# First B weights in halves, key pages gathered earlier, and the own C units moved ahead of the V units

## What was changed

Six things change together. (1) The first two B weight tiles are loaded and split in halves of four k rows; their order among the x tiles changes, the first x tile is split in two pieces, the second B unit runs beside the first with no lag, and 18 matmuls of zeros are made in place of 14. (2) On ScalarE and VectorE the splits of B 2 and B 3 and the first convolution come ahead of steps of the softplus of dt. (3) GpSimd issues the last key pages during B 3, and writes the cumulative sum after them. (4) The turning of B 2 and B 3 comes later, and with it all that lies in the first K unit. (5) The decode logits use PSUM bank 5 in place of bank 3, so the wait for them lies inside the second K unit. (6) The four C units come between K 1 and V 0; the turning of the decode output and of the first values moves into slot 0. Cut to its core:

```diff
-U_V = U_K + 2
-U_C = U_V + 2
-U_SLOT = U_C + GROUPS
+U_C = U_K + 2
+U_V = U_C + GROUPS
+U_SLOT = U_V + 2
...
-LAG = 3
-ZEROS = 14
+FIRST = KT // 2
+XHALF = 514
+ZEROS = 18
...
@@ block.sync
             sp.dma_start(wdt, wdt_in).then_inc(s_w[0], 16)
-            load(U_B)
+            load_half(0, 0)
             for k in range(KT):
-                if k == LAG + 1:
-                    load(U_B + 1)
+                if 1 <= k <= 2:
+                    load_half(k - 1, 1)
                 sp.dma_start(xin[k], x_in[:, k, :]).then_inc(s_x[k], 16)
+                if k == 0:
+                    load_half(1, 0)
...
@@ block.tensor
-            for k in range(KT + LAG):
...
+            def second(k):
+
+                pe.wait_ge(s_wl, 2 + 2 * (k >= FIRST))
+                for n in range(3):
+                    op = k_step(U_B + 1, 0, k, n)
+                return op
+
+            for k in range(KT):
+                pe.wait_ge(s_x[k], 16)
+                op = dt_step(k)
+                if k == KT - 1:
+                    op.then_inc(s_unit, 1)
+                pe.wait_ge(s_wl, 1 + 2 * (k >= FIRST))
+                for n in range(3):
+                    pe.wait_ge(s_xl, k + 2 if k or n else 1)
+                    op = k_step(U_B, 3, k, n)
+                if k == KT - 1:
+                    op.then_inc(s_unit, 1)
+                elif k < KT - 2:
+                    second(k)
+            second(KT - 2)
+            second(KT - 1).then_inc(s_unit, 1)
...
                 own_tokens(U_Q + n, PS[:, 3 + n % 3, 0:W])
-                if n == 1:
+                if n == 3:
                     turn_b(2)
-                if n == KT - 2:
-                    turn_b(3)
...
             def between_keys(i):
                 if i == 1:
+                    turn_b(3)
+                elif i == 5:
                     turn_dt()
-                elif i % 2 == 1 and 3 <= i < 19:
-                    turn_keys(i // 2 - 1)
-                    if i == 13:
+                elif i % 2 == 0 and 6 <= i < 22:
+                    turn_keys(i // 2 - 3)
+                    if i == 16:
                         key_logits(0)
-                elif i == 21:
+                elif i == 23:
                     key_logits(1)
 
             all_tokens(U_K, 0, [between_keys])
-            pe.wait_ge(s_zev, 2)
-            all_tokens(U_K + 1, 3)
+            all_tokens(U_K + 1, 3, [lambda i: pe.wait_ge(s_zev, 2) if i == 2 * KT - 1 else None])
+            for n in range(GROUPS):
+                if n >= 2:
+                    pe.wait_ge(s_rawc, n - 1)
+                own_tokens(U_C + n, PS[:, 6 + n % 2, 0:CW], 4)
             pe.wait_ge(s_kv, 1)
...
@@ block.scalar
-            split_w(U_B)
+            split_half(0, 0)
             for k in range(KT):
+                if 1 <= k <= 2:
+                    split_half(k - 1, 1)
                 split_x(k)
-                if k == LAG:
-                    split_w(U_B + 1)
+                if k == 0:
+                    split_half(1, 0)
...
@@ block.gpsimd
-            pool.wait_ge(s_dt, 11)
-            pool.dma_start(cum_scr, dtu[:, 0:OWN]).then_inc(s_cumw, 16)
             for n in range(2):
                 pool.wait_ge(s_piece, n + 1)
                 key_pages(1 + n)
...
             for n in range(2):
                 pool.wait_ge(s_piece, n + 3)
-                key_pages(4 + n)
-            pool.wait_ge(s_unit, U_B + 4)
-            key_pages(6)
+                key_pages(4 + 2 * n)
+                key_pages(5 + 2 * n)
+            pool.wait_ge(s_dt, 11)
+            pool.dma_start(cum_scr, dtu[:, 0:OWN]).then_inc(s_cumw, 16)
             keep_tail(3, 19)
-            key_pages(7)
```

More of the change, by code:

```diff
@@ L230, in build @@
         xdt = cut(work, 4096, 2, 128)
-        rawc = cut(work, 0, GROUPS, RAWC + 1)
-        accc = cut(work, 1024, GROUPS, ACCC)
+        rawc = cut(work, 1024, GROUPS, RAWC + 1)
+        accc = cut(work, 1024 + GROUPS * (RAWC + 1), GROUPS, ACCC)
         wdT = cut(work, 2048, BLOCKS, 128)
@@ L255, in build @@
         s_xh, s_xl, s_wh, s_wl = sem("s_xh"), sem("s_xl"), sem("s_wh"), sem("s_wl")
+        s_wa = [sem("s_wa0"), sem("s_wa1")]
         s_ptab, s_pidx = sem("s_ptab"), sem("s_pidx")
@@ L319, in loaded, with halves @@
             return s_w[place[u]], 16 * loads[u]
+        def halves(i):
+            return i + 1 + min(i + 1, 2)
         def evacuated(o):
@@ L335, in load @@
                 if old in SPLIT and place[u] < RING:
-                    sp.wait_ge(s_wl, SPLIT.index(old) + 1)
+                    sp.wait_ge(s_wl, halves(SPLIT.index(old)))
                 elif old is not None:
@@ L339, in load, with load_half @@
                 sp.dma_start(tile_at(u).rearrange("p k n -> p (k n)"), w_in[u - 1]).then_inc(s_w[place[u]], 16)
+            def load_half(n, half):
+                lo, hi = FIRST * half, FIRST * half + FIRST
+                u = U_B + n
+                sp.dma_start(tile_at(u)[:, lo:hi, :].rearrange("p k n -> p (k n)"),
+                             w_in[u - 1][:, 128 * lo:128 * hi]).then_inc(s_w[place[u]] if half else s_wa[n], 16)
             sp.dma_start(wdt, wdt_in).then_inc(s_w[0], 16)
-            load(U_B)
+            load_half(0, 0)
             for k in range(KT):
-                if k == LAG + 1:
-                    load(U_B + 1)
+                if 1 <= k <= 2:
+                    load_half(k - 1, 1)
                 sp.dma_start(xin[k], x_in[:, k, :]).then_inc(s_x[k], 16)
+                if k == 0:
+                    load_half(1, 0)
             sp.dma_start(headp[:, :], headp_in).then_inc(s_par, 16)
@@ L392, in all_tokens @@
             def all_tokens(u, b0, between=(), pages=False):
-                pe.wait_ge(s_wl, SPLIT.index(u) + 1)
+                pe.wait_ge(s_wl, halves(SPLIT.index(u)))
                 for n in range(3):
@@ L513, in key_logits @@
                 for jb in range(BLOCKS):
-                    op = mm(PS[ROWS * jb:ROWS * jb + ROWS, 3, :], qbd[:, c, :], kst[c][:, jb, :], start=(c == 0),
+                    op = mm(PS[ROWS * jb:ROWS * jb + ROWS, 5, :], qbd[:, c, :], kst[c][:, jb, :], start=(c == 0),
                             stop=(c == 1))
@@ L538, in between_values @@
                     pe.wait_ge(s_dd, 2)
+                    pe.wait_ge(s_rawc, GROUPS)
                     mm(PS[:, 7, 0:1], later[:, 0:128], ld[:, 0:1], start=True, stop=True).then_inc(s_off, 1)
@@ L555, in _, with turn_decode, turn_values @@
             op.then_inc(s_od, 1)
[L556 to L569, removed]
+            def turn_decode():
+                pe.wait_ge(s_odv, 1)
+                for c in range(2):
+                    op = mm(PS[:, 7, 256 + 16 * c:272 + 16 * c], odv[:, 128 * c:128 * c + 128],
+                            later[:, 128:128 + SB_HEADS], start=True, stop=True)
+                op.then_inc(s_odt, 1)
+            def turn_values():
+                pe.wait_ge(s_odc, 4)
+                pe.wait_ge(s_kv, 3)
+                turn_tokens(vT[:, 0, :], 6).then_inc(s_vtr, 1)
             Y, PV, SIN, SOWN = (PS[:, 7, 128 * n:128 * n + 128] for n in range(4))
@@ L666, in _ @@
                 own_tokens(u, PS[:, z_bank(t), 0:W])
+                if t == 0:
+                    turn_decode()
                 if t >= 2:
@@ L673, in between @@
                     if t == 0:
+                        if i == 3:
+                            turn_values()
                         if i == KT - 1:
@@ L698, in _ @@
                     pe.wait_ge(s_raw, GROUPS + t)
-                else:
-                    pe.wait_ge(s_rawc, GROUPS)
                 all_tokens(u + 1, 0, [between])
@@ L795, in split_x @@
                 act.wait_ge(s_x[k], 16)
-                nc.scalar.copy(xh[:, k, :], xin[k]).then_inc(s_xh, 1)
+                for lo, hi in ((0, XHALF), (XHALF, NT)) if k == 0 else ((0, NT),):
+                    nc.scalar.copy(xh[:, k, lo:hi], xin[k][:, lo:hi]).then_inc(s_xh, 1)
             def keep_raw(i, ct, b0):
@@ L816, in keep_all, with split_half @@
             def keep_all(n, dst, b0):
-                act.wait_ge(s_unit, U_K + n + 1)
+                act.wait_ge(s_unit, U_K + n + 1 if n < 2 else U_V + n - 1)
                 nc.scalar.copy(dst.rearrange("p (a b) -> p a b", a=3), PS[:, b0:b0 + 3, 0:NPIECE]).then_inc(s_kv, 1)
-            split_w(U_B)
+            def split_half(n, half):
+                act.wait_ge(s_w[place[U_B + n]] if half else s_wa[n], 16)
+                rows = slice(FIRST * half, FIRST * half + FIRST)
+                nc.scalar.copy(wh[:, n, rows, :], tile_at(U_B + n)[:, rows, :]).then_inc(s_wh, 1)
+            split_half(0, 0)
             for k in range(KT):
+                if 1 <= k <= 2:
+                    split_half(k - 1, 1)
                 split_x(k)
-                if k == LAG:
-                    split_w(U_B + 1)
+                if k == 0:
+                    split_half(1, 0)
             act.preload_act_table_set("natural_log_exp_and_others")
@@ L828, in _ @@
```

(59 more changed lines are left out.)

## What the kernel has to compute

```python
proj = x @ w_in                                    # 1024 prompt tokens, 8 decode tokens
z, xbc, dt, q, k, v, gates = jnp.split(proj, IN_SPLITS, axis=-1)
xbc, conv_state = causal_dwconv(xbc, conv_prev, conv_w, conv_b)      # 4 taps, silu
xs, bm, cm = jnp.split(xbc, [D_INNER, D_INNER + SSM_GROUPS * D_STATE], axis=-1)
dt = jax.nn.softplus(dt + dt_bias)
y, h_last = ssd_scan(xs_h, dt, a, bm, cm, h0)      # y_off = C h_in, y_diag = (C B^T) x
# decode: 2048 past keys and values in pages of 128, found by a page table
k_past, v_past = gather_pages(cache_k, page_table), gather_pages(cache_v, page_table)
z = (q . k) * d ** -0.5 + bias;  A = sigmoid(z) * prod(1 - sigmoid(z_later));  o = A @ v
```

## Where the time went without the edit

| what | value |
|---|---|
| time, median of 3 runs | 704.54 us (698.74 to 705.96) |
| profiled execution: its time | 701.08 us |
| profiled execution: span of the slowest core (core 3) | 699.2 us |
| spans of cores 0 to 3 | 688.3, 691.4, 693.0, 699.2 us |
| spans of cores 4 to 7 | 683.4, 682.2, 680.6, 681.3 us |
| TensorE (PE) busy | 670.8 us, 96% |
| VectorE (DVE), ScalarE (ACT), GpSimd (POOL) busy | 359.7, 302.6, 238.9 us |
| mean granted clock of TensorE, core 3 and core 7 | 0.974, 0.992 |
| mean DMA rate | 147 GB/s |

### Its profile

How to read it: one execution, slowest core, us unless ns; L and a number is a source line. 1 busy time by engine, 2 the same in 40 slices (tenths; PEclk the granted TensorE clock), 3 DMA queues, 4 the chain that set the end, 5 groups by cost and what they waited for, 6 DMA issues and landing times.

```text
span 699.2 us, 12711 instructions; the slowest of 8 cores (680.6 to 699.2 us)
## 1 busy us (share of the span) xinstructions
PE 670.8 (96%) x5236; PEld 639.1 (91%) x5236; DVE 359.7 (51%) x550; ACT 302.6 (43%) x527; POOL 238.9 (34%) x328
## 2 busy tenths in 40 slices
PE   6999988699999999999999999999999999999995
PEld 4889887599989999999999999999999999999995
DVE  3377643014688788788878888777102023000013
ACT  4363313103577777667666677764310023110001
POOL 0026306301236554456554655445210122220011
PEclk8999979699999999999999999999999999999998
DMA  8643743104322222222122222225999988988920
GB/s 221 216 136 92 215 132 97 55 31 111 98 72 80 81 80 67 77 80 70 34 74 80 81 80 80 69 77 155 319 342 315 309 290 262 301 299 294 299 75 31
DMA packets 36265, 102.65 MB, mean 147 GB/s; under 512 B 4944, under 2 KB 12656, under 8 KB 36208
## 3 DMA queue, kind: packets, MB, share of 16 engines
q1 hardware_dynamic: 27184, 92.37, 41.5%
q0 software_dynamic: 2112, 5.27, 2.6%
q10 hardware_dynamic: 6912, 4.20, 2.1%
HBM read 98.83 MB, written 2.99 MB: 146 GB/s over the span
## 4 chain that ended last, share of the span: by engine, by line
PE 85%; DVE 6%; DMA 3%; ACT 3%; issue 2%; SPq 0%; DVEq 0%
PE PS L714 29%; PE PS L382 13%; PE PS L383 11%; PE PS L384 11%; PE PS L421 4%; PE PS L427 4%; PE PS L634 4%; DMA ring<-w 2%; PE PS L620 2%; PE PS L603 2%; DMA work<-x 1%; ACT work L784 1%; DVE xs L1131 1%; DVE wl L1108 1%; PE PS L583 1%
## 5 line engine op out<-in xcount | busy, mean ns | idle before, releaser
L382 PE MATMUL PS<-xh,wh 128*128 128x342 f32 x576 | 194.6, 338 | 7.2 <-DVE wl L1108 3.8
L383 PE MATMUL PS<-xl,wh 128*128 128x342 f32 x576 | 187.1, 325 | 5.1 <-issue 5.1
L384 PE MATMUL PS<-xh,wl 128*128 128x342 f32 x576 | 186.8, 324 | 1.2 <-issue 1.2
L784 ACT ACTIVATE work<-work 128x1024 f32<-128x1024 f32 (+5 forms) x82 | 77.3, 945 | 139.4 <-DVE work L1322 71.9
L382 PEld LDWEIGHTS PS<-xh,wh 128*128 128x128 f32 x576 | 110.9, 193 | 22.4 <-issue 20.5
L383 PEld LDWEIGHTS PS<-xl,wh 128*128 128x128 f32 x576 | 111.2, 193 | 4.1 <-issue 4.1
L384 PEld LDWEIGHTS PS<-xh,wl 128*128 128x128 f32 x576 | 111.1, 193 | 3.8 <-issue 3.8
L1131 DVE SCALAR_TENSOR_TENSOR xs<-raw,convp_sb,xs 128x1028 f32<-128x1028 f32 x60 | 82.8, 1380 | 2.1
L1481 DVE SCALAR_TENSOR_TENSOR work<-work,PS 128x129 f32<-128x129 f32 x8 | 2.3, 290 | 100.7 <-PE PS L714 100.7
L421 PE MATMUL PS<-xo,ring 128*128 128x129 f32 (+1 forms) x448 | 54.0, 275 | 0.2 <-issue 0.2
L421 PEld LDWEIGHTS PS<-xo,ring 128*128 128x128 f32 x448 | 52.0, 191 | 0.7 <-issue 0.7
(11 more groups left out here) (229 smaller groups left out, 1136.9 us busy)
## 6 DMA issues: line engine op xcount, KB each, us to landing
ring<-w SPq DMA_DIRECT2D x92, 512.0 KB, 5.6
late<-w SPq DMA_DIRECT2D x72, 512.0 KB, 5.7
work<-x SPq DMA_DIRECT2D x4, 513.0 KB, 10.8
big<-x SPq DMA_DIRECT2D x4, 513.0 KB, 13.8
big<-cum_scr ACTq DMA_DIRECT2D x16, 128.0 KB, 3.0
kT_v<-h ACTq DMA_DIRECT2D x16, 64.0 KB, 2.5
hl<-hlast POOLq DMA_DIRECT2D x16, 64.0 KB, 4.1
hd<-kT_v ACTq DMA_DIRECT2D x16, 64.0 KB, 2.8
```

The source lines that it names most:

```text
L382: mm(out, w_hi, hi, start=start, stop=False)
L383: mm(out, w_hi, lo, start=False, stop=False)
L384: return mm(out, w_lo, hi, start=False, stop=stop)
L784: return nc.scalar.activation(out, in_, f, **kw)
```

## Forecast, written ahead of the run

TensorE, 96% busy, was taken as the bound, so gains come from its idle stretches and low clock on the slowest core: 2 + 1 + 0.8 + 2 + 4 = 9.8 us, less a little, giving 695.5 us; range 688 to 702.5 us.

## Measured

Change in run time: -0.45%.

The changed kernel takes 695.32 us (median of 22 executions) where the kernel before took 699.75 us in 22 executions run beside it; the ratio is 0.9955, 95% interval 0.9934 to 0.9975, so 3.1 us of 698 us (by the interval, 1.7 to 4.6 us). The ratio compares only executions in which neither die was slowed by a lower granted clock, so it isn't the ratio of the two medians. The profiled execution took 695.50 us, its slowest core (core 5) 693.5 us.

What follows compares the result with a forecast made beforehand.

Steps and rivals of the forecast that it cites:

- The first B pass about 2 us earlier, with no new wait behind it: At the start: less loaded ahead of the first x tile and a smaller split let TensorE begin about 2 us earlier.
- the 1 us of the earlier weight split: At 44.56 us: splitting weights earlier removes a TensorE wait of 1.03 us, counted as 1 us.
- 0.8 us from turning B 2 later: At 74.36 us: turning B 2 later removes a TensorE wait of 0.81 us, counted as 0.8 us.
- 2 us at the entry to the first K unit, by less load on the DMA: Before the first K unit: key pages gathered earlier remove most of TensorE's 2.47 us wait for weights, about 2 us.
- 4 us of clock behind it: After the K entry: clock of 0.66 over 14 us loses 4.8 us; without the long wait, say 4 us returns.
- The other bank for the decode logits brings nothing: Decode logits: the other PSUM bank removes a wait that cost nothing, counted as 0.
- Moving the C units costs nothing: C units moved ahead of V: only reorders equal work on an engine busy on both sides, counted as 0.
- The prediction's strongest way to end slower: Between K and V: TensorE stands some microseconds, then half clock for 14 us, giving 712 us; slower by over 1% 0.06.
- The stretch of gaps from 118 to 140 us stays: From 118 to 140 us: 7.9 us idle at clock 0.69, ended by nothing the profile shows, taken to stay.

## Afterwards

### Why the prediction was right on the time, and its sum wrong

The prediction said 695.5 us, a gain of 9.8 us less a little on 704.54 us. The time was 695.32 us, but the gain only 3.1 us (ratio 0.9955). That the number was met is luck: the 704.54 us, a median of 3, was high by 4.8 us (22 executions gave 699.75 us), and the sum was too large by 6.7 us. Two things make up the 6.7 us. With the move of the C units alone undone the kernel gained 6.1 us (ratio 0.9913), so that move, taken as 0, took back 2.9 us, about half of what the rest brought. The other 3.7 us are the 0.8 us that did not come, and terms that were read from the slowest core of one profile and that other cores had less of; that part is argued from the rows below and not shown by a run.

- **The first B pass about 2 us earlier, with no new wait behind it.** It came 1.5 us earlier on the slowest core (11.88 against 13.35 us). More came from the clock, which the sum left out: in the first 18 us it was granted at 0.81 to 0.83 before and at 1.00 on seven of eight cores after, so a pass of the first unit took 0.32 us and not 0.49. That no new wait would come was wrong: one of 0.6 to 1.8 us for the second x tile took some back on every core. In all, with the 1 us of the earlier weight split, the Q units began 3.9 us earlier on the slowest core (65.61 against 69.47 us) where 3 us were forecast; the size was somewhat low, and a part of it came by the clock and not by the steps named.
- **0.8 us from turning B 2 later: wrong.** The wait of 0.81 us in the Q units was replaced by one of 1.50 us, on all eight cores. ScalarE runs the third convolution's silu and the copy of the fourth B unit ahead of its first copy of a Q unit, as it did before. With the turning out of the way TensorE came to the fourth Q unit sooner, and that unit needs the bank of the first.
- **2 us at the entry to the first K unit, by less load on the DMA.** The wait shrank from 2.47 to 1.45 us and the weights landed in 6.97 us, not 7.99: half the size on the profiled slowest core. The wait is gone on five cores and 0.98 to 1.63 us on the other three, but seven of the eight cores had only 0.75 to 1.87 us of it to lose.
- **4 us of clock behind it.** The granted clock from 90 to 104 us rose from 0.66 to 1.00, on the core that was slowest before. But cores 0, 1, 6 and 7 had 1.00 there already and core 5 0.88, so most cores had little or nothing of the 4 us to gain.
- **The other bank for the decode logits brings nothing.** It removed a wait of 0.33 us between the two K units that all eight cores had before: TensorE was busy 39.67 of the 40 us from 100 to 140 us on cores 4 to 7 before, and all 40.00 on cores 0 to 3 after.
- **Moving the C units costs nothing: the step that failed.** It was argued that this only reorders equal work on a busy TensorE. Slot 0 is the first of the 16 slots of z, x, scan and attention. Up to it the sum held on the slowest core: the profiled slowest core began slot 0 at 161.10 us after and at 171.38 us before, 10.3 us earlier (about 1 us of it work put off into the slot). Then slot 0 took 23.0 us where it had taken 18.4 us, and of the 10.3 us only 5.6 us were left. The main cause is VectorE's list: the split of slot 0's x weights, the C convolutions and the value copies all stand behind the copies of the decode output. Before, TensorE had the four C units (some 8 us) to work on while VectorE did them; now it waits for VectorE, 2.1 us for the split and 1.5 us for a value copy. With the C units alone put back the kernel took 690.48 us, ratio 0.9913 (0.9891 to 0.9936), 2.9 us better than the whole change; moved alone in the kernel before, they made slot 0 23.0 us long on all cores; and with VectorE's order alone changed, three C convolutions and the split ahead of the decode output, slot 0 took 19.2 us and both waits were gone. The Trainium skill, "PSUM — Partial Sum Buffer", section "Engine vs sequencer instructions", says that VectorE's queue is strictly first in, first out; the trace agrees: VectorE idled 15.87 us ahead of the decode output while the C convolutions, ready from 123.40 us, and the split, ready from 137 us, stood behind it. It had idled as long before the change; what the change added is that TensorE waits for it.
- **The prediction's strongest way to end slower** placed the new wait between K and V and gave 712 us. Its price doesn't add up: 14 us at half clock lose 7 us, and with some microseconds of standing that makes some 706 us. Between K and V TensorE did not wait on cores without gaps; the wait came one stage later, where moved matmuls had made another engine late. On core 2 half clock followed as well: passes of 0.49 us for 3.5 us behind an idle time of 2.09 us. The Trainium skill, "TensorE: Matmul & The Clock Gate", section "HAM oscillation — how this bites in real kernels", tells of matmuls that begin at half rate behind a wait for data, one longer than this. Here core 2 shows the half rate behind 2.09 us, and core 3, which had the same wait, stayed at 0.32 us.
- **The stretch of gaps from 118 to 140 us stays.** It did, on the other die (TensorE idle for 4.1 of the 22 us at a clock of 0.72 on core 5), and it still sets the slowest core: 690.1 us against 679.6 us by die. It comes with the gathering of the value pages: without that gather no core had a gap; held back by 12 us, the gaps moved from 113.48 us to behind 122 us. Which die has them goes with the chip and not with the kernel: cores 0 to 3 in three profiled kernels on one chip, cores 4 to 7 in two on another. Spans of the kernel before agree: in one execution on the first chip 689 to 697 us on cores 0 to 3 against 679 and 681 us on cores 4 and 5, in one on the second 677 to 682 us on cores 0 to 3 against 687 to 694 us on cores 4 to 7. Why only one die has them is open.

### What to carry to other kernels

A piece of work that is moved between two full stretches of the busiest engine is not free by that: look for the other engines' lists that hang on its result, and at what stands behind that wait in them. Ask too what that work had been covering: here four C units had hidden a burst of VectorE's. Idle time of an engine just ahead of a burst (15.87 us here) is where its independent work belongs. And a gain read from the slowest core of one profile has to be looked up on the others: clock spells and stalls that one core had are not won in each execution.

### What was not expected of the hardware

While GpSimd issued indirect loads of the value pages (16, one every 1.2 us), engines of one die stood without anything that the profile shows to wait for. It isn't TensorE's own: on core 6 after, ScalarE, SyncE and GpSimd at the time show

```profile
122.71 0.27 ACT L920 COPY work<-PS 128x131 f32<-128x131 f32 x1 [6.13 <-remote]
```
```profile
122.70 4.75 SPq L345 DMA_DIRECT2D ring<-w  x3
```
```profile
119.84 0.95 POOL L1558 DMA_INDIRECT big<-cache_v,pidx  x1 [0.30 <-issue]
```

ScalarE copied the first C unit at 122.71 us and SyncE issued the next weight load at 122.70 us, two microseconds after GpSimd's last page. On core 3, which has no gaps, both came at 117.50 us. Several engines released at one time, right behind the gather, suggest something that they share, such as the supply of their instructions; that was only argued, and no run here tells it from another shared path. The key pages are gathered in the same way from 44 us on. In the kernel before they brought no such gaps up to 70 us: on core 3 the one idle time of TensorE there is the 1.03 us for VectorE. But they aren't free of them. With the C units moved alone in the kernel before, core 3, of the die with the gaps, shows while key pages are issued

```profile
70.31 1.23 DVE L1141 COPY btok<-PS 128x1024 f32<-128x1024 f32 x1 [7.78 <-remote]
```

where core 4 has VectorE idle for 3.41 us ahead of the same copy, and TensorE of core 3 then stood for 3.76 us at 77.82 us where core 4 stood for 0.69.

On the chip whose kernel before took 708 to 731 us the granted clock fell late. With the C units put back, cores 4 to 7, which had no gaps, ran at 0.81 from 540 to 660 us and ended at 700.1 to 701.7 us, while cores 0 to 3, of which two had lost some 8 us in gaps, stayed at 1.00 and ended at 677.2 to 687.7 us. Time lost in gaps doesn't tell which cores are spared: with the C units moved alone in the kernel before, cores 0 and 1, idle for 5.2 and 7.5 us between 100 and 140 us, had 0.81 from 540 us on, and cores 2 and 3 of the same die 1.00.
